# Gate matrices built between the tiles of the second expert input half, with earlier wide tiles and one routing wait

**Profile.** One profiled execution on the slowest core, in us unless ns is written; L12 is line 12 of the kernel. 1 busy time (PEld: TensorE's weight loads), 2 busy tenths in 40 slices (PEclk: granted clock), 3 DMA queues, 4 the chain that ended last, 5 costly groups with the idle time before them and its releaser, 6 DMA issues.

```text
span 1787.1 us, 31571 instructions
## 1 busy us (share of the span) xinstructions
PE 1696.0 (95%) x10752; PEld 1496.8 (84%) x10752; DVE 1108.2 (62%) x1987; ACT 925.4 (52%) x1531; POOL 757.3 (42%) x409
## 2 busy tenths in 40 slices
PE   9988999999999877999999999988999999799998
PEld 8867999999888766888888879956899988589997
DVE  2674365922543598777888777353655569565555
ACT  4463555555555677455454555242555564345554
POOL 4410568887888899000000003400355655005553
PEclk8999999999999999999999999999999999999999
DMA  6302555555777500888888864301556644055553
GB/s 217 106 32 71 172 171 186 177 182 206 282 282 282 177 1 13 281 285 291 293 292 284 286 231 163 95 24 48 177 182 185 190 150 131 1 166 188 188 180 126
DMA packets 86334, 312.33 MB, mean 175 GB/s; under 512 B 9840, under 2 KB 9840, under 8 KB 86128
## 3 DMA queue, kind: packets, MB, share of 16 engines
q1 hardware_dynamic: 85968, 309.35, 51.7%
q0 software_dynamic: 288, 1.97, 0.3%
HBM read 310.23 MB, written 1.05 MB: 174 GB/s over the span
## 4 chain that ended last, share of the span: by engine, by line
PE 78%; DVE 7%; POOL 7%; ACT 4%; issue 4%; DVEq 1%; POOLq 0%; ACTq 0%
PE psr L1052 19%; PE psr L764 18%; PE psr L824 14%; PE psr L827 7%; PE acc_all L764 7%; POOL sq L2481 5%; PE psr L752 3%; PE psr L959 2%; PE psr L713 1%; POOL wl L512 1%; DVE wl L512 1%; DVE arena L2399 1%; ACT wh L503 1%; PE psr L862 1%; DVE sq L1848 1%
## 5 line engine op out<-in xcount | busy, mean ns | idle before, releaser
L512 POOL TENSOR_TENSOR wl<-ring,wh 128x1024 fp32r<-128x1024 f32 x264 | 641.8, 2432 | 646.8 <-ACT wh L503 640.7
L503 ACT ACTIVATE wh<-ring 128x1024 fp32r<-128x1024 f32 x458 | 482.6, 1054 | 304.7 <-PE psr L764 173.9
L824 PE MATMUL psr<-hb,wh 128*128 128x512 f32 x1152 | 289.5, 393 | 0.7 <-DVE hb L1863 0.7
L512 DVE TENSOR_TENSOR wl<-ring,wh 128x1024 fp32r<-128x1024 f32 x194 | 240.3, 1239 | 59.0 <-ACT wh L503 58.0
L1052 PE MATMUL psr<-wh,hb 128*128 128x512 f32 x1024 | 252.9, 389 | 1.9 <-DVE hb L2178 1.9
L764 PE MATMUL psr<-hb,wh 128*128 128x256 f32 x1776 | 238.3, 287 | 4.7 <-DVE hb L1860 2.8
L824 PEld LDWEIGHTS psr<-hb,wh 128*128 128x128 f32 x1152 | 206.9, 189 | 38.9 <-DVE hb L1863 2.2
L764 PEld LDWEIGHTS psr<-hb,wh 128*128 128x128 f32 x1776 | 225.1, 195 | 8.5 <-issue 3.2
L1052 PEld LDWEIGHTS psr<-wh,hb 128*128 128x128 f32 x1024 | 192.1, 188 | 41.9 <-issue 2.0
L827 PEld LDWEIGHTS psr<-hb,wl 128*128 128x128 f32 x1152 | 156.9, 190 | 13.5 <-DVE wl L512 1.7
L827 PE MATMUL psr<-hb,wl 128*128 128x256 f32 x1152 | 161.0, 283 | 1.0 <-DVE wl L512 0.8
(11 more groups left out here) (357 smaller groups left out, 2482.7 us busy)
## 6 DMA issues: line engine op xcount, KB each, us to landing
ring<-in_peer_u SPq DMA_DIRECT2D x128, 512.0 KB, 3.5
ring<-in_peer_v SPq DMA_DIRECT2D x128, 512.0 KB, 4.9
sq<-in_ada_w SPq DMA_DIRECT2D x96, 512.0 KB, 3.8
ring<-in_ffn_a SPq DMA_DIRECT2D x44, 512.0 KB, 3.9
ring<-in_ffn_b SPq DMA_DIRECT2D x44, 512.0 KB, 3.5
ring<-in_ffn_d SPq DMA_DIRECT2D x44, 512.0 KB, 3.5
ring<-in_pw SPq DMA_DIRECT2D x24, 512.0 KB, 3.6
ring<-in_w_in SPq DMA_DIRECT2D x18, 512.0 KB, 3.6
```

What stands on the lines that cost most here:

```text
L503: nc.scalar.activation(wh[:, q % 2, :], ring[:, s, :], ACT.Copy).then_inc(high_ready, 1)
L512: eng.tensor_tensor(wl[:, q % 2, :], ring[:, n % NS, :], wh[:, q % 2, :], ALU.subtract)\
L824: mm(ps[:, :], wh[:, b, chunk(k)], hb[:, k, :, :], start=(k == 0), stop=False, skip_group_check=True)
```

**Starting point.**

| | before |
|---|---|
| timed runs (median; lowest to highest) | 1791.12 us; 1788.84 to 1792.03 us |
| span of the profiled execution | 1787.1 us (its own time isn't among the timed runs) |
| TensorE matmul busy, whole span | 1696.0 us (95%) |
| VectorE, ScalarE, GpSimd busy, whole span | 1108.2, 925.4, 757.3 us |
| granted TensorE clock, mean | 0.987 |
| input tiles 0 to 63 | about 240 to 425 us in the profile |
| routing: VectorE waits for ScalarE's `Exp` (line 2097) | 80.4 us in two waits, the longest 60.3 us |
| routing: TensorE waits for VectorE (line 2099) | 1.5 us |
| input tiles 64 to 127 | from 430.9 us to about 610 us |
| gate groups | from about 610 us to about 712 us |
| 480 to 520 us, busy of 40 us: PE, DVE, ACT, POOL | 40.0, 23.2, 22.6, 34.6 us, at 277 GB/s |
| 640 to 660 us, busy of 20 us: PE, DVE, ACT, POOL | 14.6, 18.5, 15.2, 20.0 us, at 0 GB/s |
| 720 to 760 us (output tiles), busy of 40 us: PE, DVE, ACT, POOL | 40.0, 32.4, 20.1, 0 us, at 277 GB/s |

**Computes.**

```python
def block(xt):                      # xt: tokens x 1024
    q = (xt @ w_q).reshape(TOKEN_BLOCK, PEER_HEADS, 2, PEER_HALF_DIM)
    sc = jnp.einsum('thcd,chnd->thcn', q, sub_keys)
    top_s, top_i = lax.top_k(sc, k)                       # k = 16 of 128 keys, 8 heads, 2 halves
    cand_s = top_s[:, :, 0, :, None] + top_s[:, :, 1, None, :]
    cand_i = top_i[:, :, 0, :, None] * 128 + top_i[:, :, 1, None, :]
    best_s, best_pos = lax.top_k(cand_s.reshape(TOKEN_BLOCK, PEER_HEADS, k * k), k)
    idx = jnp.take_along_axis(cand_i.reshape(...), best_pos, axis=-1)
    g = jax.nn.softmax(best_s, axis=-1)
    pre = jnp.einsum('td,thkd->thk', xt, u[idx])          # u: 16384 experts x 1024
    coef = g * jax.nn.gelu(pre, approximate=False)
    return jnp.einsum('thk,thkd->td', coef, v[idx])
```

**Change tried.**

- Tiles 40 to 63 become wide as well (`UN` is 40). Routing for both token blocks shares one `Exp` after tile 39, and TensorE turns the routing result after tile 43 (`UR`).
- ScalarE writes ones into the arena's second half during tiles 44 to 59. From tile 64 on, TensorE computes one gate group after each input tile, and VectorE multiplies it into all of `arena`, so that the second half holds bare gates. The pre-activations of those tiles are added and sent through Gelu in `lanes`, and a new VectorE multiplication of 128x512 for each two tiles multiplies them onto the gates.
- `oneA` and `oneB` get places of their own (`hot`, and spent constants). Of each four-row group, VectorE now makes two `oneA` rows, GpSimd one and ScalarE one; before it was one or none, two, and one or two.
- The first 16 `ada_w` tiles are worked off one for each input tile from tile 46 to 61, the next 16 one for each four input tiles.

```diff
--- before
+++ after
 UT = J // 2
+UN = 40
+UR = UN + 4
 H2, VD = 6, 128
...
 ADA_U = 32
+ADA_CTX = 16
+ADA_FROM = 46
+def ada_after(m):
+    return ADA_FROM + m if m < ADA_CTX else UT + 4 * (m - ADA_CTX)
...
     g += [("ss", tb, q) for tb in range(TB) for q in range(4)]
-    g += [("u", c) for c in range(UT // 2)]
+    g += [("u", c) for c in range(UN // 2)]
+    g += [("uw", c) for c in range(UN, UR)]
     g += [("rt", 0), ("rt", 1)]
-    g += [("uw", c) for c in range(UT, J)]
-    g += [("g", c) for c in range(T // GB)]
+    g += [("uw", c) for c in range(UR, UT)]
+    for c in range(T // GB):
+        g += [("uw", UT + c), ("g", c)]
     g += [("vs", q) for q in range(4)] + [("vt", q) for q in range(4)]
...
         pos_i = sb("pos_i", [P, TB], I32)
-        ms = sb("ms", [P, T])
-        rms = sb("rms", [P, T])
-        rinv = sb("rinv", [P, T])
+        lanes = sb("lanes", [P, 4 * T])
+        ms, rms, rinv = (lanes[:, n * T:(n + 1) * T] for n in range(3))
+        hot = sb("hot", [P, 3 * GB * P])
         rT = sb("rT", [P, 4, T])
...
         r_s, r_iu, r_i = halves("s"), halves("iu", U32), halves("i")
-        r_b, r_bu = halves("b", n=PH), halves("bu", U32, n=PH)
+        r_b = a2r["b"].rearrange("p (b h k) -> p b h k", b=TB, h=PH)
+        r_bu = halves("bu", U32, n=PH)
         r_ab, r_au = halves("ab", n=2), halves("au", U32, n=2)
         r_out = a2r["out"].rearrange("p (b q n) -> p b q n", b=TB, q=3)
-        oneA = sq[:, 0:2 * GB * P].rearrange("p (b g n) -> p b g n", b=2, g=GB)
-        oneB = sq[:, 1024:1024 + 2 * GB * P].rearrange("p (b g n) -> p b g n", b=2, g=GB)
+        oneA = hot[:, 0:2 * GB * P].rearrange("p (b g n) -> p b g n", b=2, g=GB)
+        spent = co["ntri"][0]
+        oneB = [part.rearrange("p (g n) -> p g n", g=GB)
+                for part in (hot[:, 2 * GB * P:3 * GB * P], cst[:, spent:spent + GB * P])]
...
+            ada_loads = {48: (0, 1)}
+            for m in range(2, ADA_U):
+                c = ada_after(m - 2)
+                ada_loads[c + 5 if m < ADA_CTX + 2 else c + 6] = (m,)
             n = NS
...
-                    count = UT // NS - 1
+                    count = UR // NS - 1
                     with sp.Fori(0, count) as it:
...
                     n += NS * count
-                elif kind == "u" and TILES[n][1] == UT:
-                    load_both(n, 0)
-                    with sp.Fori(0, UT // NS - 1) as it:
-                        load_both(n + NS, 2, it)
-                    n += UT
+                elif kind == "u" and TILES[n][1] >= UR:
+                    load(n)
+                    for m in ada_loads.get(TILES[n][1], ()):
+                        load_ada(m)
+                    n += 1
                 elif kind == "v" and TILES[n][1] == NS:
-                    full(sp, ("g", T // GB - 1))
                     load_ada(ADA_U)
...
-            def expert_in_wide():
-                t0, g0 = TILE_NO["u", UT], GROUP_NO["uw", UT]
-                with pe.Fori(0, UT // NB) as it:
+            def expert_in_wide(first, last):
+                t0, g0 = TILE_NO["u", first], GROUP_NO["uw", first]
+                with pe.Fori(0, (last - first) // NB) as it:
                     for i in range(NB):
...
                         wide_product(t0 + i, psr[b], it, NB)
-                g_at[0] += UT
+                g_at[0] += last - first
+            def expert_in_gated():
+                t0, g0 = TILE_NO["u", UT], GROUP_NO["uw", UT]
+                with pe.Fori(0, T // GB // 2) as it:
+                    for i in range(2):
+                        b, ub = use(g0 + 2 * i, NB)
+                        pe.wait_ge(bank_drained[b], it + ub)
+                        wide_product(t0 + i, psr[b], it, 2)
+                        b, ub = use(g0 + 2 * i + 1, NB)
+                        pe.wait_ge(bank_drained[b], it + ub)
+                        pe.wait_ge(rows_by_dve, it * 2 + (i + 1))
+                        pe.wait_ge(rows_by_act, it * 2 + (i + 1))
+                        pe.wait_ge(rows_by_pool, it * 2 + (i + 1))
+                        for g in range(GB):
+                            last = mm(psr[b][:, g * P:(g + 1) * P], oneA[:, i, g, :], oneB[i][:, g, :], start=True, stop=True)
+                        last.then_inc(bank_full[b], 1)
+                g_at[0] += 2 * (T // GB)
...
                 t0, g0 = TILE_NO["u", 0], GROUP_NO["u", 0]
-                with pe.Fori(0, UT // 2 // NB) as it:
+                with pe.Fori(0, UN // 2 // NB) as it:
                     for i in range(NB):
...
                                           (0,) if j == 0 else (), it=it, per=2 * NB)
-                g_at[0] += UT // 2
+                g_at[0] += UN // 2
             expert_in()
+            expert_in_wide(UN, UR)
...
                 fills(last, ("rt", n))
-            expert_in_wide()
-            for c in range(T // GB):
...
-                fills(last, ("g", c))
+            expert_in_wide(UR, UT)
+            expert_in_gated()
...
-            def gelu_pair(c, it=None):
+            with act.Fori(0, UN // (2 * NB)) as it:
+                activate(it)
+            act.wait_ge(router_max, TB)
+            A(r_b[:, :, :, :], r_b[:, :, :, :], ACT.Exp).then_inc(router_exp, 1)
+            nc.scalar.preload_act_table_set("gelu_and_others")
+            def gelu_pair(c):
                 for n in (c, c + 1):
-                    b, ub = use(GROUP_NO["uw", n], NB)
-                    act.wait_ge(bank_drained[b], ub + 1 if it is None else it + (ub + 1))
...
-                A(r_b[:, :, :], r_b[:, :, :], ACT.Exp).then_inc(router_exp, 1)
+                    drained(act, ("uw", n))
+                pair = lanes[:, c % 4 * T:(c % 4 + 2) * T]
+                A(arena[:, c * T:(c + 2) * T] if c < UT else pair, pair, ACT.Gelu).then_inc(activated, 1)
+            def move_right(c):
+                n = TILE_NO["u", c]
+                if is_split(n + 2):
+                    split_high(n + 2)
+                used(act, n)
+                if c >= UT + 4:
+                    act.wait_ge(multiplied, (c - UT) // 2 - 1)
+                elif c >= UN + 4:
+                    act.wait_ge(activated, (c - UN) // 2 - 1)
+                A(rights[c % 4], psr[GROUP_NO["uw", c] % NB][:, T:2 * T], ACT.Copy).then_inc(right_moved, 1)
+                if c % 2 == 0 and c > UN:
+                    gelu_pair(c - 2)
+            def weigh(g_no):
+                t = g_no * GB + GB - 1
+                if g_no >= 2:
+                    full(act, ("g", g_no - 2))
+                row = oneA[:, g_no % 2, GB - 1, :]
+                A(row, iota, ACT.Abs, scale=-1.0, bias=rT[:, 0, t:t + 1]).then_inc(distances, 1)
+                act.wait_ge(distances, g_no + 1)
+                A(row, row, ACT.Relu, scale=rT[:, 3, t:t + 1], bias=rT[:, 2, t:t + 1]).then_inc(rows_by_act, 1)
+            for c in range(UN, UR):
+                move_right(c)
             for n in range(2):
...
                        ("rt", n))
-            nc.scalar.preload_act_table_set("gelu_and_others")
-            activate_wide(UT)
...
-                ins.then_inc(rows_by_act, 1)
+            for c in range(UR, UT):
+                move_right(c)
+                if c < UR + UT // 4:
+                    a = (UT + 4 * (c - UR)) * T
+                    A(arena[:, a:a + 4 * T], ones[:, 0:1].broadcast_to([P, 4 * T]), ACT.Copy)
             drained(act, ("rt", 0))
             drained(act, ("rt", 1))
-            def first_rows():
-                act.wait_ge(ada_used, ADA_U)
-                weigh(0)
-            activate_wide(J - NB, rows=first_rows)
+            act.wait_ge(ada_used, ADA_CTX)
+            weigh(0)
+            weigh(1)
+            for c in range(UT, J):
+                move_right(c)
+                if 2 <= c - UT + 1 < T // GB:
+                    weigh(c - UT + 1)
             gelu_pair(J - 2)
-            for c in range(1, T // GB):
-                weigh(c)
...
-            for i in range(NB):
-                drained(act, ("g", T // GB - 1 - i))
+            drained(act, ("g", T // GB - 2))
+            drained(act, ("g", T // GB - 1))
+            act.wait_ge(multiplied, UT // 2)
             c_highs(0)
...
                          s_h[:, :, 1, :].unsqueeze(2).broadcast_to([P, PH, TOPK, TOPK]), ALU.add))
-                top16(r_b, r_bu, [cand[:, m, :] for m in range(PH)])
-                st.do(V.tensor_copy(small[:, 40:48], r_b[:, :, 0]))
-                TT(r_b[:, :, :], r_b[:, :, :], small[:, 40:48].unsqueeze(2).broadcast_to([P, PH, TOPK]),
+                best = r_b[:, tb, :, :]
+                top16(best, r_bu, [cand[:, m, :] for m in range(PH)])
+                st.do(V.tensor_copy(small[:, 40:48], best[:, :, 0]))
+                TT(best, best, small[:, 40:48].unsqueeze(2).broadcast_to([P, PH, TOPK]),
                    ALU.subtract).then_inc(router_max, 1)
...
                     st.do(V.tensor_reduce(r_out[:, tb, c, :], oh, AX.X, ALU.add))
-                dve.wait_ge(router_exp, tb + 1)
```

(128 more changed lines are left out.)

**Effect.** Change in run time: -2.3%.

The changed kernel took 1748.18 us (median; 1747.57 to 1753.29) against 1790.9 us (1788.84 to 1792.03) of the kernel before: ratio 0.9773, 95% interval 0.9758 to 0.9789, that is about 42.7 us less. The profiled execution had a span of 1746.4 us against 1787.1 us.

The account below looks back on a forecast made before the run. Input tiles 64 to 127 were taken as bound by TensorE, the gate groups by GpSimd, and the joint turns by TensorE. Savings of 45 us less 8 and 3 us gave net 34 us: 1757 us, range 1746 to 1776 us.

Parts of the forecast that it names:

- TensorE binds a turn of one input tile and one gate group: Tiles 64 to 127: wide tile 2.80 us plus gate matmuls 0.92 us, 3.72 us a turn; 64 turns 238 instead of 280 us.
- VectorE needs 3.3 us of a turn: Turns: add 0.42, gate product 0.69, oneA and oneB rows 1.48, half a new product 0.33, quarter modulation 0.33 us.
- GpSimd needs 3.20 us: Turns of tile and gate group: GpSimd's 2.41 us plus one row of 0.79 us, below TensorE's 3.72 us.
- The earlier wide tiles and the single routing wait: Before tile 64: 24 early tiles made wide save 2 us, the routing wait another 1.5 us.
- 8 us given back in tiles 46 to 61: Stalls from two VectorE passes a tile, ScalarE writing ones, and two 512 KB loads a tile through a two-slot buffer: 8 us.
- The prediction's 3.1 us a tile for VectorE's passes: Tiles 46 to 61: two passes of 1.21 us and more each beside the add, about 3.1 us a tile against 2.80.
- 3 us given back in the turns: Turns of tile and gate group: VectorE at 88%, its order not always fitting, costs 3 us.
- The other side: VectorE and ScalarE slow beside busy GpSimd: turn 4.6 us, 64 turns 294 us, about 1808 us; chance of slower 0.03.
- the sum of 45 us: Whole change before losses: 42 us from the turns, 2 us from early wide tiles, 1.5 us from the routing wait.
- The net: Whole kernel: the 45 us sum less the 8 us and 3 us given back, 34 us gained.

Follow-up runs that it names:

- the early part: Kernel before with only tiles 40 to 63 wide, one Exp after tile 39, routing result turned after tile 43: 1784.88 us against 1789.06 us, ratio 0.9983.

**Why the prediction held, and which of its terms were mis-sized.**

The main cause of the gain is that TensorE, which idled a quarter of the time in a separate gate stage of about 100 us while GpSimd built rows, now does the same gate matmuls between the input tiles, and that GpSimd was relieved of one of its two rows at the same time. From the first input tile to the first output tile the kernel before took 473.8 us and the changed kernel 433.8 us. The new sharing alone makes the kernel slower, and the interleaving alone gives a small part of the gain:

| first input to first output tile | two rows a group on GpSimd | one row |
|---|---|---|
| gate groups after all tiles | 473.8 us (470.2 with the early part) | 490.2 us (without the early part) |
| gate groups between the tiles | 466.0 us | 433.8 us |

Of the 466.0 us some 7 us are one event, a VectorE multiplication that waited 12.38 us beside GpSimd. The pace of one tile and one group shows the two parts without it: 2.79 + 1.55 = 4.34 us in the kernel before, 2.79 + 1.83 = 4.62 us with the new sharing alone, 4.13 us with the interleaving alone, 3.69 us with both.

The times agree, the first two of one run each: 1780.4 us for groups between the tiles with the old sharing, 1803.15 us for the new sharing without interleaving, 1748.18 us for both.

- **TensorE binds a turn of one input tile and one gate group, predicted 3.72 us: held.** Measured 3.69 us over 60 turns, TensorE busy for 40.0 of 40 us. With three of four gate matmuls left out the kernel took 1737.35 us, 10.8 us less by the medians (9.5 by the ratios), so those matmuls were on the path.
- **VectorE needs 3.3 us of a turn: too little, without effect on the time.** It was busy for 37.86 of 40 us, 3.49 us a turn. The new 128x512 multiplication, put at 0.66 us by the size of its neighbours, took 2.01 us, because it waited for GpSimd. Summing mean durations hid part of it, since records of successive instructions overlap by about 0.08 us. With one operand of that multiplication read from PSUM it took 0.69 us and the kernel 1748.54 us, the same: the error lay off the path. That was in part luck: VectorE had 0.2 us a turn left, and the prediction foresaw no wait of this kind. With three of the four gate matmuls left out VectorE did decide.
- **GpSimd needs 3.20 us: nearly.** Its row took 1.02 us beside the tiles, not 0.79, so 3.42 us. With the old sharing, two rows of each group on GpSimd, it bound a turn at 4.13 us.
- **The earlier wide tiles and the single routing wait, 3.5 us: held.** That part alone gave 3.6 us in the trace and 4.2 us by the medians (ratio 0.9983, 0.9973 to 0.9994).
- **8 us given back in tiles 46 to 61, by VectorE's two modulation passes a tile, ScalarE's ones and two loads a tile: the loads were the cause that the runs show, and the size was somewhat large.** Without stalls the stretch would be 187.5 us to tile 64 (as in the kernel with the early part alone), 64 turns of 3.69 us and 3.7 us to the first output tile, 427.4 us; 433.8 us were measured, so 6.4 us were given back: tile 64 begins 1.3 us late, waits 3.05 us, and runs at a granted clock of 0.83 afterwards. The `ada_w` loads are most of it: with half their bytes the stretch was 428.9 us in the one execution traced. The prediction's 3.1 us a tile for VectorE's passes came out (3.16 us on average), but for another reason than it gave: VectorE waited for the loads, and with half the bytes the passes came every 2.74 us, less than a tile's 2.79, with ScalarE writing its ones as before.
- **3 us given back in the turns because the order of VectorE's work wouldn't always fit: wrong.** TensorE shows no wait in the turns from 440 to 660 us.
- **The other side, VectorE and ScalarE slower beside a busy GpSimd, 4.6 us a turn: it didn't come.** ScalarE's rows took 392 and 495 ns against 396 and 488 before. Only VectorE's one operation with both inputs in SBUF, and GpSimd's row, became slower. (By the prediction's own terms this case comes to about 1810 us, not 1808.)

So the sum of 45 us was about right (46.5 us by the same reckoning, 473.8 - 427.4; the two stages before took 282.8 us, not 280), and the step that erred was what is given back: 11 us forecast, 6.4 us found. The net was forecast at 34 us and came out at 40.1 us over the stretch and 42.7 us by the medians. The difference between these last two is within the spread of the timed runs.

One more thing stood in the way at tile 64, as the trace suggests but no run isolates: GpSimd's queue waits for the last early modulation before the low part of tile 64, though only its row needs the buffer that this wait guards. The high part was there about 3 us before GpSimd began at 429.94 us. Moving the wait behind the low part was left untried; the first gate group would still wait for VectorE's rows, the last of which ends at 432.3 us, where the group began at 433.38 us.

**What to carry to other kernels.**

When one stage is bound by a helper engine and the stage beside it by TensorE, interleave them, but count every engine's sum over the joint turn: the work must be shared out anew, for the sharing that is best in one order (1.55 against 1.83 us a group here) is the wrong one in the other (4.13 against 3.69 us a turn). Look at which engine is second and by how much; here a gain on TensorE is worth no more than 0.2 us a turn before VectorE binds. An operand in PSUM brought VectorE's share from 94% to 80%, in a kernel that leaves out part of the result; the two weren't tried together. A VectorE operation with both inputs in SBUF can't be priced by its size beside a busy GpSimd. Work that is squeezed into fewer tiles to make room, as the `ada_w` loads here, brings its bandwidth along: 1 MB a tile at 2.79 us asks for 375 GB/s, and 347 GB/s came at most.

**What the runs showed of the hardware.**

- **VectorE and GpSimd block each other when a VectorE operation has both inputs in SBUF.** The 128x512 multiplication took 2.01 us with both inputs in SBUF and 0.69 us with one in PSUM; GpSimd's row of 128x128 took 1.02 us on average in the first kernel and 0.79 us in the second. The timeline shows that it is a wait and not a shared rate:

```profile
502.81 2.41 POOL L530 TENSOR_TENSOR wl<-ring,wh 128x1024 fp32r<-128x1024 f32 x1 [0.50 <-ACT wh L521]
...
503.97 1.80 DVE L2188 TENSOR_TENSOR arena<-lanes,arena 128x512 f32<-128x512 f32 x1
...
505.20 1.23 POOL L2523 TENSOR_SCALAR hot<-cst,rT 128x128 f32<-128x128 f32 x1
```

  The multiplication is issued while GpSimd's low part runs and ends 0.55 us after that has ended (505.22 to 505.77 us); then GpSimd's row, issued at 505.20 us, ends 0.66 us after the multiplication. The Trainium skill, "SBUF — State Buffer", section "SBUF: two separate sides", calls the pair of ports that the two engines share "an **exclusive lock**, not a bandwidth split", taken by a VectorE operation with two SBUF inputs against a GpSimd operation that reads SBUF, for the whole instruction. These rows agree with it.
- **The wait can outlast several GpSimd instructions.** In the kernel with the interleaving and the old sharing, where GpSimd runs without a gap, 30 of the 32 multiplications took 0.68 to 0.92 us, one took 2.43 us, and one, issued at 592.05 us while a low part ran, took 12.38 us, through that low part and nine more GpSimd instructions. It ended at 604.43 us, 0.55 us after the last of them (601.55 + 2.33 us), the same 0.55 us as above. Why it didn't come in between them, as the others did, stays open.
- **Loads.** The highest rate over 10 us in tiles 46 to 61 was 347 GB/s, with 0.99 of the DMA engines' time busy, from 410 to 420 us; with the interleaving and the old sharing it was 356 GB/s there. The Trainium skill, "DMA: Bandwidth & Descriptors", section "Where 436 GB/s comes from", puts what HBM gives one core at about 358 GB/s. This stretch stays just under it, but it is no ceiling for this kernel: from 30 to 40 us the kernel before moved 369 GB/s, at a DMA share of 0.97.
- **The clock.** Between tiles, one wait of 3.05 us was followed by a stretch with a granted clock of 0.83 (10 us mean). The clock was still 1.00 while TensorE waited; it fell behind the wait, to 0.50, the 1.2 GHz level, and was back at 1.00 from 437 us:

```profile
434.00:435.00 1.00, 1.00 (x7) 1.00 (x6) 0.00 (x0) 1.00 (x3) 1.00 (x1) 0.50 1.04 422
```

  In it 1.54 us passed from a gate group's start to the next product's instead of 0.81. In the kernel with half-size loads the wait was 1.21 us, the clock stayed at 1.00, and the group after it took 0.81 us.
